# Half of the tokens through all experts densely on TensorE, the other half with rows scaled by ACT and added by Pool

### Which function is being tuned?

```python
def reference(x, ...):                     # x: 1 x 512 x 1024, float32
    xn = rms_norm(h, norm1_g)
    proj = xn @ w_in                       # convolution, q/k/v, indexer and gates
    y_a = short_conv_mixer(b_gate, c_gate, xt, conv_w)
    y_b = dsa_attention(q, k, v, qi, ki, wi)          # 8 heads, top 128 keys
    merged = jax.nn.sigmoid(ga) * y_a + jax.nn.sigmoid(gb) * y_b
    h = h + merged @ w_o
    hn = rms_norm(h, norm2_g)
    return h + peer_layer(hn, peer_wq, peer_k1, peer_k2, peer_u, peer_v)

def block(xc):                             # peer_layer, 128 tokens at a time
    q = (xc @ peer_wq).reshape(TOKEN_BLOCK, PEER_HEADS, 2, PEER_HALF)   # 8 heads
    s1, s2 = ...                           # q against 128 keys of either half
    v1, i1 = lax.top_k(s1, PEER_TOPK)      # 16 of 128
    v2, i2 = lax.top_k(s2, PEER_TOPK)
    cand = (v1[..., :, None] + v2[..., None, :]).reshape(...)
    top_s, pos = lax.top_k(cand, PEER_TOPK)           # 16 of the 256 sums
    eidx = jnp.take_along_axis(cidx, pos, axis=-1)    # expert i1 * 128 + i2, of 16384
    g = jax.nn.softmax(top_s, axis=-1)
    ue = peer_u[eidx]
    ve = peer_v[eidx]
    act = jax.nn.gelu(jnp.einsum('td,thkd->thk', xc, ue), approximate=False)
    return jnp.einsum('thk,thkd->td', g * act, ve)
```

### Which lines change?

Tokens 0 to 255 (blocks 0 and 1) keep the gathers: 256 rows in 128 pairs. VectorE forms the two dot products of a pair and the weights, ACT scales both v rows by them in the ring slots, and Pool adds each row to the residual and then issues the gather into the slot that this frees. Diagonal matrices and their products are gone.

Tokens 256 to 511 (blocks 2 and 3) run through all 16384 experts in two halves. `hidden` multiplies the tokens by all u of the half, with a Gelu on the way out of PSUM; `gates` turns the routing choices into a dense gate matrix, by products of one-hot matrices that VectorE builds for 8 tokens at a time; VectorE multiplies it into the hidden values; `values` multiplies the result by all v and sums in PSUM. The weights `ud` and `vd` come through four slots of 512 KB, 256 units in all. The gates of the first half are built beside pairs 37 to 44, the Gelus of the two halves are taken by ACT from pair 22 on (two a pair) and from pair 69 on (one a pair); the gates of the second half come behind the last pair. These numbers follow from the constants below: the routings of the dense blocks, one a pair from pair 18 on, end with pair 35.

Routing scores go through DRAM, and are loaded again ahead of each routing. The attention is done beside pairs 0 to 7, two steps a pair; output projection and queries of blocks 1 to 3 use unsplit float32 products.

```diff
+GB = 2
+GHEADS = GB * PH
+STEPS = GHEADS * PTOP
+PAIRS = STEPS // 2
+DB = NT - GB
+DTOK = DB * P
+SB = SEQ - P
+HALVES = 2
+CH = NKEY // HALVES
+GT = 8
+GROUPS = DTOK // GT
+SLOTS = 4
+V_QUERY = 8
+V_DENSE = V_QUERY + 2 * PH
+SCS = 3
+
+ATT_SLOTS = 8
...
+NORM_SLOT = 11
+NORM_OUT_SLOT = 12
+SCORE_SLOT = 13
...
+def plan_routes():
+
+    at = [[] for _ in range(PAIRS)]
+    own = list(range(1, GHEADS))
+    dense = list(range(DB * PH))
+    order, now = [], None
+    for p in range(PAIRS):
+        for _ in range(1 if p < SCORE_SLOT + 2 else 3 if dense or now else 1):
+            if now is None:
+                if own and p >= 8 * (own[0] - 1) + 1:
+                    now = [("own", own.pop(0)), 0]
+                elif dense and p >= SCORE_SLOT + 4 + dense[0] // DB:
+                    now = [("dense", dense.pop(0)), 0]
+                else:
+                    break
+                order.append(now[0])
+            at[p].append((len(order), now[0], now[1]))
+            now[1] += 1
+            if now[1] == 3:
+                now = None
+    return at, order
...
+GATE_SLOT = ROUTED_SLOT + 2
+GATE_SLOTS = 8
+GROUPS_A_SLOT = GROUPS // GATE_SLOTS
+H_SLOT = (22, GATE_SLOT + 32)
+H_PER_SLOT = (2, 1)
...
+        act_h = arena[:, arena_q:arena_q + CH * DTOK].rearrange("p (c t) -> p c t", c=CH)
+        picks = maskreg[:, 0:3 * DTOK].rearrange("p (a b j) -> p a b j", a=3, b=DB)
+        picksT = hn[:, 0, 0:3 * DB, :].rearrange("p (a b) t -> p a (b t)", a=3)
+        hot1 = [r.rearrange("p (t n) -> p t n", t=GT) for r in (kreg, vreg)]
+        hot2 = maskreg[:, 0:2 * GT * CH].rearrange("p (s t n) -> p s t n", s=2, t=GT)
...
+            def fetch_stream(v):
+
+                if v >= SLOTS:
+                    sp.wait_ge(st_used, v - SLOTS + 1)
+                if v < V_DENSE:
+                    src = w_units[U_OUT + v]
+                else:
+                    half, c = divmod(v - V_DENSE, 2 * CH)
+                    src = ud[half * CH + c] if c < CH else vd[half * CH + c - CH]
+                sp.dma_start(stream[:, v % SLOTS, :], src).then_inc(st_in[v % SLOTS], 16)
...
+            for v in range(V_DENSE + SLOTS, V_DENSE + HALVES * 2 * CH):
+                fetch_stream(v)
...
+            for g in range(2 * ATT_SLOTS):
+                attention(g)
+
+            pe.wait_ge(o_used, UNITS)
+            for v in range(V_QUERY):
+                s, q = divmod(v, 4)
+                w = stream_unit(v).rearrange("p (c n) -> p c n", c=2)
+                for b in range(1, NT):
+                    for c in range(2):
+                        k = 2 * q + c
+                        ins = pe.matmul(banks[:, ([0, 1, 2], [3, 6, 7])[s][b - 1], :], mixed[:, k, b * P:(b + 1) * P], w[:, c, :],
+                                        start=(k == 0), stop=(k == KC - 1))
+                ins.then_inc(st_used, 1)
...
-            def experts(r, i):
-
-                late = i >= I_QUERY
-                pair = i % 2 if late else 0
-
-                pe.wait_ge(acc_free, r + (i + (1 if i > I_QUERY else 2)))
-                for k in range(PTOP):
-                    pe.wait_ge(diag_done, r * PTOP + (i * PTOP + k + 1))
-                    for s in range(2):
-                        ins = pe.matmul(banks[:, 4 + 2 * pair + s, :], diag[:, k % DIAGS, :],
-                                        slots[:, slot(k), D + s * 512:D + (s + 1) * 512],
-                                        start=(k == 0), stop=(k == PTOP - 1))
-                    ins.then_inc(row_free, 1)
...
+                    for k in range(KC):
+                        ins = pe.matmul(banks[:, a, 0:SB], w[:, k, :], hn[:, :, k, :], start=(k == 0), stop=(k == KC - 1))
+                    ins.then_inc(st_used, 1)
...
+            def hidden(half):
+                for c in range(CH):
+                    v = V_DENSE + half * 2 * CH + c
+                    w = stream_unit(v).rearrange("p (k c) -> p k c", k=KC)
+                    pair = c // 2
+                    if c % 2 == 0 and pair >= 4:
+                        pe.wait_ge(h_out, half * CH // 2 + pair - 3)
+                    for k in range(KC):
+                        ins = pe.matmul(banks[:, pair % 4, c % 2 * DTOK:(c % 2 + 1) * DTOK], w[:, k, :], hn[:, GB - 1:, k, :],
+                                        start=(k == 0), stop=(k == KC - 1))
+                    ins.then_inc(st_used, 1)
...
+            def gates(half):
+                pe.wait_ge(h_out, (half + 1) * CH // 2)
+                for g in range(GROUPS):
+                    pe.wait_ge(hot_done, half * GROUPS + g + 1)
+                    if g >= 4:
+                        pe.wait_ge(gated, half * GROUPS + g - 3)
+                    for t in range(GT):
+                        ins = pe.matmul(banks[:, g % 4, t * CH:(t + 1) * CH], hot1[g % 2][:, t, :], hot2[:, g % 2, t, :],
+                                        start=True, stop=True)
+                    ins.then_inc(gate_done, 1)
+
+            def values(half):
+                pe.wait_ge(gated, (half + 1) * GROUPS)
+                for c in range(CH):
+                    w = stream_unit(V_DENSE + half * 2 * CH + CH + c)
+                    for b in range(DB):
+                        for s in range(2):
+                            ins = pe.matmul(banks[:, 4 + 2 * b + s, :], act_h[:, c, b * P:(b + 1) * P], w[:, s * 512:(s + 1) * 512],
+                                            start=(half == 0 and c == 0), stop=(half == HALVES - 1 and c == CH - 1))
+                    ins.then_inc(st_used, 1)
+
+            hidden(0)
+            turn_picks()
+            gates(0)
+            values(0)
+            hidden(1)
+            gates(1)
+            values(1)
...
+            def hidden_out(half, pair):
+
+                if half == 0 and pair == CH // 4:
+                    for h in range(PH + 2):
+                        act.wait_ge(kept[h], 16)
+                act.wait_ge(st_used, V_DENSE + half * 2 * CH + 2 * pair + 2)
+                act.activation(act_h[:, 2 * pair:2 * pair + 2, :], banks[:, pair % 4, :].rearrange("p (c t) -> p c t", c=2),
+                               ACT.Gelu).then_inc(h_out, 1)
...
+            for p in range(PAIRS):
+                act.wait_ge(dot_done, 2 * p + 2)
+                at = 2 * p % PTOP
+                act.activation(gel[:, at:at + 2], dots[:, at:at + 2], ACT.Gelu).then_inc(gel_done, 1)
+                if p == ROUTED_FIRST:
+                    act.wait_ge(xn_ready, GB)
+                exps = [(n, who, m) for m, (n, who, stage) in enumerate(ROUTES_AT[p]) if stage == 1]
+                for late in (False, True):
+                    for n, who, m in exps:
+                        if (m > 0) == late:
+                            i = who[1]
+                            gate_exp(n, gprob[:, i % 2, :] if who[0] == "own" else
+                                     picks[:, 2, i % DB, i // DB * PTOP:(i // DB + 1) * PTOP])
+                    if not late:
+                        act.wait_ge(wts_done, p + 1)
+                        for n in (2 * p, 2 * p + 1):
+                            v = slots[:, slot(n), D:]
+                            act.activation(v, v, ACT.Copy, scale=wts[:, n % PTOP:n % PTOP + 1]).then_inc(scaled, 1)
+                if p < ATT_SLOTS:
+                    for g in (2 * p, 2 * p + 1):
+                        attention(g)
...
+                for half in range(HALVES):
+                    for pair in range(CH // 2):
+                        if p == H_SLOT[half] + pair // H_PER_SLOT[half]:
+                            hidden_out(half, pair)
...
-            def experts(r, i):
-                pool.wait_ge(r_done, r + (i + 1))
-                for k in range(PTOP):
-                    if i == 0 and k == 3:
-                        pool.wait_ge(k_done, PH)
-                        pool.wait_ge(xn_ready, 1)
-                    pool.wait_ge(row_free, r * PTOP + (i * PTOP + k + 1))
-                    pool.nop(nofuse=True)
-                    pool.indirect_dma_start(slots[:, slot(k), :], None, uv,
-                                            bass.IndirectOffsetOnAxis(eidx[:, i % 2, k:k + 1], 0)).then_inc(row_in[slot(k)], 16)
-                    if k % 4 == 3:
...
+            def gather(n):
+
+                i, k = divmod(n, PTOP)
+                if k == 0:
+                    pool.wait_ge(r_done, i + 1)
+                pool.indirect_dma_start(slots[:, slot(n), :], None, uv,
+                                        bass.IndirectOffsetOnAxis(eidx[:, i % 2, k:k + 1], 0)).then_inc(row_in[slot(n)], 16)
+
+            for n in range(RING):
+                if n == 3:
+                    pool.wait_ge(k_done, PH)
+                    pool.wait_ge(xn_ready, 1)
+                gather(n)
+            for n in range(STEPS):
+                b = n // (PH * PTOP)
+                pool.wait_ge(scaled, n + 1)
+                if n >= 1:
+                    pool.wait_ge(row_free, n)
```

(190 more changed lines are left out.)

356 lines of the change are left out of this document (121 added, 235 removed).

### What did one profiled run look like?

How to read it: one execution, slowest core, us unless ns; L and a number is a source line. 1 busy time by engine, 2 the same in 40 slices (tenths; PEclk the granted TensorE clock), 3 DMA queues, 4 the chain that set the end, 5 groups by cost and what they waited for, 6 DMA issues and landing times.

```text
span 2019.8 us, 18405 instructions
## 1 busy us (share of the span) xinstructions
PE 1586.5 (79%) x4844; PEld 903.4 (45%) x4844; DVE 1374.7 (68%) x3352; ACT 389.7 (19%) x690; POOL 806.9 (40%) x618
## 2 busy tenths in 40 slices
PE   5989999877888787778888886777767776666776
PEld 4867888673444453444444442233223332222322
DVE  4269943437787877666666677766677777676666
ACT  3343233313453111111111110000000110000000
POOL 3333434323343556444444444343333443333342
PEclk9999999989998898888888898888888888888888
DMA  3212222569888886888988899998999999898897
GB/s 115 91 63 73 99 89 94 197 242 379 330 320 342 312 339 263 347 346 346 355 352 348 348 352 382 379 354 351 376 377 372 359 379 355 349 360 349 353 380 317
DMA packets 94135, 602.58 MB, mean 298 GB/s; under 512 B 10352, under 2 KB 12784, under 8 KB 28528
## 3 DMA queue, kind: packets, MB, share of 16 engines
q0 software_dynamic: 73728, 536.90, 67.4%
q1 hardware_dynamic: 20336, 64.88, 9.1%
HBM read 599.65 MB, written 2.10 MB: 298 GB/s over the span
## 4 chain that ended last, share of the span: by engine, by line
PE 50%; DVE 21%; issue 13%; DMA 12%; ACT 2%; DVEq 1%; POOL 1%; SPq 0%; POOLq 0%; ACTq 0%
PE banks L729 30%; DMA arena<-in_uv,eidx 10%; DVE arena L1408 7%; PE banks L490 6%; PE banks L492 6%; PE banks L491 6%; DVE ireg L1417 3%; PE banks L661 1%; DMA arena<-in_x 1%; DMA arena<-in_w_units 1%; ACT kiT L972 1%; DVE tokmaj L1408 1%; DVE maskreg L1408 1%; PE banks L564 1%; DVE kiT L1408 1%
## 5 line engine op out<-in xcount | busy, mean ns | idle before, releaser
L729 PE MATMUL banks<-arena,ireg 128*128 128x512 f32 x2048 | 1034.2, 665 | 384.1 <-DVE ireg L1417 383.9
L1060 POOL DMA_INDIRECT arena<-in_uv,eidx x512 | 571.6, 1116 | 863.3 <-PE banks L729 667.4
L729 PEld LDWEIGHTS banks<-arena,ireg 128*128 128x128 f32 x2048 | 431.1, 215 | 958.5 <-issue 599.1
L1408 DVE CUSTOM_DVE_ANT_0 arena<-arena,tokmaj 128x1024 f32<-128x1024 f32 x288 | 339.2, 1221 | 55.2 <-DMA arena<-in_uv,eidx 45.6
L972 ACT ACTIVATE kiT<-kiT 128x4 f32<-128x4 f32 (+1 forms) x131 | 26.9, 205 | 1139.2 <-DVE kiT L1408 1139.2
L1003 POOL TENSOR_TENSOR w_lo<-arena,w_hi 128x1024 fp32r<-128x1024 f32 x61 | 148.7, 2438 | 236.4 <-ACT w_hi L757 236.4
L1417 DVE TENSOR_SCALAR ireg<-cst,kiT 128x128 f32<-128x128 f32 x512 | 155.0, 378 | 61.3 <-ACT kiT L972 43.3
L1435 DVE TENSOR_TENSOR arena<-banks,arena 128x1024 f32<-128x1024 f32 x32 | 39.2, 1224 | 220.9 <-PE banks L729 220.9
L490 PE MATMUL banks<-x_hi,w_hi 128*128 128x512 f32 x328 | 128.7, 392 | 0.0
L492 PE MATMUL banks<-x_hi,w_lo 128*128 128x512 f32 x328 | 127.7, 389 | 0.0
L491 PE MATMUL banks<-xn_lo,w_hi 128*128 128x512 f32 x328 | 127.6, 389 | 0.0
(11 more groups left out here) (194 smaller groups left out, 1755.4 us busy)
## 6 DMA issues: line engine op xcount, KB each, us to landing
arena<-in_w_units SPq DMA_DIRECT2D x105, 512.0 KB, 3.3
arena<-in_uv,eidx POOLq DMA_INDIRECT x512, 8.8
arena<-in_x SPq DMA_DIRECT2D x4, 512.0 KB, 7.3
arena<-in_x SPq DMA_DIRECT2D x1, 2048.0 KB, 13.9
out_h<-arena SPq DMA_DIRECT2D x1, 1536.0 KB, 5.3
vreg<-in_keys_t SPq DMA_DIRECT2D x8, 128.0 KB, 9.3
arena<-in_rows SPq DMA_DIRECT2D x1, 512.0 KB, 15.0
kreg<-in_rows SPq DMA_DIRECT2D x1, 512.0 KB, 10.0
```

The source lines that it names most:

```text
L729: ins = pe.matmul(banks[:, 4 + 2 * pair + s, :], diag[:, k % DIAGS, :], slots[:, slot(k), D + s * 512:D + (s + 1) * 512], start=(k == 0), ...
L1060: pool.indirect_dma_start(slots[:, slot(k), :], None, uv, bass.IndirectOffsetOnAxis(eidx[:, i % 2, k:k + 1], 0)).then_inc(row_in[slot(k)], 16)
L1408: dve.tensor_tensor_reduce(out=dotjunk(i, k), in0=slots[:, slot(k), 0:D], in1=token, scale=1.0, scalar=0.0, op0=ALU.mult, op1=ALU.add, acc ...
```

### How long did it take before?

| what | before |
|---|---|
| median of 3 runs | 2018.11 us (2009.79 to 2020.08) |
| span of the profiled execution | 2019.8 us |
| time of the profiled execution | 2020.08 us |
| PE busy | 1586.5 us (79%) |
| VectorE (DVE) busy | 1374.7 us (68%) |
| ACT busy | 389.7 us (19%) |
| Pool busy | 806.9 us (40%) |
| moved by the gathers' DMA queue | 536.90 MB, 67.4% of 16 engines' span |
| moved by the direct queue | 64.88 MB, 9.1% |

### What was predicted before the run?

Gathers set the pace before; after, the larger engine of each stage was summed in program order: 600 us, 700, 940, 1080, 1745 after the last pairs, then second gates, last values and store to 2100 us, range 1985 to 2240.

### What happened to the run time?

New time over old: 1.1026, so slower.

The kernel got slower: 2225.7 us (median of 4 runs, 2217.2 to 2228.48) against 2015.05 us (2009.79 to 2020.08), a ratio of 1.1026 on record, 95% interval 1.099 to 1.1062 (the two medians alone give 1.1045). That is 210 us more, with half of the gathers gone.

The account below looks back on a forecast made before the run.

Parts of the forecast that it names:

- an add of 3.27 us on Pool: Slow case for Pool's add, as long as one multiplication took before: the kernel ends near 2240 us.
- The tail of 350 us behind the last pair eats the saving: After the last pair at 1745 us: second gates 110, last values 240 and the store, with nothing left to gather.
- The first hidden half 240 us and the last values 240, at the high clock: Dense products on TensorE: 512 of 256 columns in the hidden half, 256 in the last values, 240 us each.
- A pair costs Pool two adds and two issues, 2.37 and 1.16 us each, with waits 7.4 us: Gather loop on Pool: about 3.7 us a row with waits; the last 83 pairs at 7.4 take 615 us.
- a 50 us wait of ACT for the second hidden half: Within the last 83 pairs: 50 us added to their 615, bringing the forecast to 1745 us.
- the forecast's case for a faster kernel: Pool overlaps issue and add to 3.3 us a row, TensorE holds high clock: near 1960 us; chance of faster 0.22.
- First gates beside eight pairs, 140 us: Gate matrix of the first half: 32 groups of 3.3 us on VectorE beside eight pairs, 140 us, to 1080.
- Attention, projection and norm to 600 us, the queries 100 us: Opening stages: attention with pairs 0 to 7, projection and norm to 600 us (an estimate); queries and key scores to 700.

### Why the forecast had the direction and missed the size

The forecast was 2100 us, about 4% slower; measured were 2225.7 against 2015.05, 10.3% slower by the ratio on record. The range (1985 to 2240) holds the time, but of 210 us more only 85 were foreseen. That the range holds it is luck: its upper end stood for an add of 3.27 us on Pool, and the add took 2.44 in the mean.

**The main cause of the outcome** is the dense half, a chain on TensorE that the saved gathers do not shorten, together with the place of its second gates (the gates turn the routing choices of the dense tokens into a matrix, once for either half of the experts). The chain runs from the queries (635 us) to the end; the two hidden halves (tokens times all u) and the two value halves (times all v) alone take 232, 237, 224 and 228 us with TensorE busy. VectorE's program puts the second gates behind the last gathered pair, so TensorE sits all but idle from 1631 to 1885 us, and 336 us of dense work follow with no gather beside them. With these gates moved beside the pairs, and nothing else changed, the kernel took 2062.97 us: 163 of the 210 us lost come back. The second cause is Pool's add, by its own 2.44 us a row and by the turns that it takes with VectorE: with the add left out as well the kernel took 1979.77 us, 83 less. The two gate stages got shorter by 41 and 55 us there, and the second hidden half longer by 23. With the gap closed and no add of Pool at all, the kernel is 1.7% faster than before (0.9778 to 0.9874), so in this order of stages even leaving out the add gave no more.

Step by step:

- *The tail of 350 us behind the last pair eats the saving.* Right: 336 us (second gates 108, values 228), and moving the gates showed that the place matters, not only the work.
- *The first hidden half 240 us and the last values 240, at the high clock.* Right within 12 us: 232 and 228 at a granted clock of 0.99.
- *A pair costs Pool two adds and two issues, 2.37 and 1.16 us each, with waits 7.4 us.* This step failed, in the term of the issue. The issue was priced as in the kernel before, Pool and VectorE were summed as if neither held up the other, and the 83 pairs behind the first gates took 715 us where 665, with a 50 us wait of ACT for the second hidden half, were forecast. These are Pool's adds and then its issues in the three stretches of these pairs (length, busy us and number, granted clock, DMA share, GB/s):

```profile
1170.00:1394.00 224.00, 121.94 (x50) 0.99 0.96 384
1394.00:1631.00 237.00, 133.17 (x55) 0.98 0.96 379
1631.00:1885.00 254.00, 149.70 (x62) 0.50 0.65 230
```

```profile
1170.00:1394.00 224.00, 68.79 (x50) 0.99 0.96 384
1394.00:1631.00 237.00, 77.43 (x54) 0.98 0.96 379
1631.00:1885.00 254.00, 86.01 (x54) 0.50 0.65 230
```

  The adds took 2.44 us each, near the forecast, and Pool's idle time, 78 us, is also what the forecast had (28 of waits and the 50). The issues took 1.47 us each instead of 1.16, which over 158 issues is 49 us, the whole miss. The 44 issues that met no dot product of VectorE took 0.95 us; of the 114 others, 106 took more than 1.6. The add makes this worse: it reads SBUF, and while it does VectorE's operations with two SBUF inputs do not finish (a multiplication of two elements takes 2.2 us in the last pairs, and 0.16 without the add), so that dot products run in the gaps between adds, where Pool issues. With a fill of zeros in the add's place 92 of the 158 issues met one, and the mean issue fell to 1.24 us. The wait of ACT was there (44.3 us in all, 34.0 in one piece), with TensorE at a clock of 0.98; the forecast's case for a faster kernel had counted on the high clock to remove it. That case was given as 1960 us, but its own terms (83 pairs at 6.6 us instead of 7.4, and no wait) make about 1984.
- *First gates beside eight pairs, 140 us.* Mis-sized by the same omission: 174 us, and 134 both with the add left out and with a fill of zeros, which reads nothing, in its place. One operation of 512 elements takes 1.15 us there and 0.68 in the second gates, which have no pairs beside them.
- *Attention, projection and norm to 600 us, the queries 100 us.* Both too small: 635 us, then 129. Pool's add is not the reason, as without it these stages ended at 634 and took 129 us again. In the queries TensorE was busy 102.7 of the 129 us, which is the forecast, and idle for most of the rest ahead of the key scores: ACT copies the queries out of PSUM only at the end of its own pair, as here in the timeline of the change (start us, length us, first TensorE, then ACT).

```profile
700.56 1.62 PE L768 MATMUL banks<-vreg,kreg 128*128 128x128 f32 x6 [5.16 <-issue]
```

```profile
699.68 0.31 ACT L1029 ACTIVATE kiT<-kiT,gstat 128x16 f32<-128x16 f32 x1
699.75 0.33 ACTq L1024 DMA_DIRECT2D ireg<-score_d  x1
699.90 0.19 ACT L1029 ACTIVATION_READ_ACCUMULATOR kiT<-kiT,gstat 128x1 f32 x1
699.99 0.85 ACT L1036 ACTIVATE kreg<-banks 128x384 f32<-128x384 f32 x2
```

  TensorE has waited 5.16 us when ACT, behind an exponential of the routing, comes to the copy (L1036) that releases it; seven such waits make 23.2 us. In the attention TensorE waited 46.4 us for ACT to scale the probabilities. Neither wait was in the sum. No run changed either, so what they cost is read from this trace only and not shown by an experiment.

Over the stages the misses are +35 (attention to norm), +29 (queries), -8 (first hidden half), +34 (first gates), +50 (the 83 pairs) and -19 us (the tail with the store): 121 us, the difference between 2100 us and the span of 2221. So 84 us come from Pool and VectorE holding each other up (34 in the gates, which the runs show, and 50 in the pairs, which are read from the trace), 64 arose in the stages in which TensorE waited for ACT, and terms set too high by 27 hide a part.

The Trainium skill's page "SBUF — State Buffer" (section "Who interferes with whom") states that a VectorE instruction with two SBUF inputs contends with a GpSimd instruction that reads SBUF, and not with one that only writes it. The traces agree in both halves: the two-element multiplication takes 1253 ns in the mean with adds, 173 with fills.

### What carries over to other kernels?

When two halves of a kernel run on different engines, sum each engine's program in its own order: the time goes where one half waits for a step that stands behind the other half's last piece, and such a step is worth moving before anything is made faster. An add on Pool is not free for VectorE, nor are VectorE's dot products for Pool's issues: where both engines work in one loop, price Pool's adds and issues and VectorE's operations with two SBUF inputs as if they took turns. And work out first the chain that the new half makes: here, with the second gates moved and no add at all, it left 1.7%.

### What did the runs show of the hardware that was not expected?

- Even an operation of two elements a partition can be held up for the length of an add. These are the two-element multiplication (L1489) over the run with adds, and without them: min, median and max ns.

```profile
L1489 DVE TENSOR_TENSOR kiT<-kiT x128: 147/1152/2962, 464.7 to 1868.4; 128x2 f32<-128x2 f32 x128
```

```profile
L1489 DVE TENSOR_TENSOR kiT<-kiT x128: 151/160/164, 468.5 to 1735.1; 128x2 f32<-128x2 f32 x128
```

- An issue of a gather on Pool, 0.95 us by itself, took 1.65 to 2.0 us in 106 of the 114 cases in which it met a dot product of VectorE, in the 83 pairs behind the first gates.
- A search for the largest values (one SBUF input) is untouched: 428 ns median with adds and without. So is the product of the gates with the hidden values, which has one input in PSUM and one in SBUF: 685 ns in the mean beside the adds, 690 without them. But a shift of 16 integers a partition, one SBUF input too, has a median of 846 ns with adds, 275 with fills and 175 with neither. The same page of the Trainium skill says that copies, casts and operations with a scalar can enter a mode that uses both ports; these medians are in line with it, though no run shows the mode in which the shift ran.
- TensorE's granted clock was 0.50 (1.2 GHz) from 1631 us on, while it idled, and stayed there through the second gates, although the profile has it busy for 106 of those 108 us; in the values right behind them it was 0.99.
